# High and low parts of the sample tokens side by side in one stationary operand of w_down

**Trace summary.** One profiled execution on the slowest core, in us unless ns is written; L12 is line 12 of the kernel. 1 busy time (PEld: TensorE's weight loads), 2 busy tenths in 40 slices (PEclk: granted clock), 3 DMA queues, 4 the chain that ended last, 5 costly groups with the idle time before them and its releaser, 6 DMA issues.

```text
span 980.9 us, 17706 instructions
## 1 busy us (share of the span) xinstructions
PE 940.2 (96%) x6733; PEld 853.6 (87%) x6733; DVE 568.5 (58%) x1029; ACT 404.4 (41%) x767; POOL 221.0 (23%) x281
## 2 busy tenths in 40 slices
PE   4999999999999999899898999999999999999996
PEld 2899999998788878799786999999999997777775
DVE  4366587997565664577365566666666664113114
ACT  6333254554455434522243544455555453212112
POOL 6443243554433523132000011111111101000000
PEclk9999999999999999999999999999999999999999
DMA  7665542422200001152601222222222222232212
GB/s 220 145 177 184 130 108 56 122 66 65 53 23 2 24 23 44 50 178 91 165 18 43 66 85 86 86 78 74 83 86 86 86 86 86 65 95 72 86 65 97
DMA packets 110897, 84.58 MB, mean 86 GB/s; under 512 B 12978, under 2 KB 97850, under 8 KB 110776
## 3 DMA queue, kind: packets, MB, share of 16 engines
q1 hardware_dynamic: 104368, 65.64, 23.3%
q0 software_dynamic: 4048, 15.19, 5.5%
q10 hardware_dynamic: 2426, 2.98, 1.0%
HBM read 78.71 MB, written 7.18 MB: 88 GB/s over the span
## 4 chain that ended last, share of the span: by engine, by line
PE 84%; DVE 8%; ACT 2%; DMA 2%; issue 2%; POOL 1%; POOLq 0%; ACTq 0%; DVEq 0%; SPq 0%
PE ps L1595 23%; PE ps L1597 23%; PE ps L1596 23%; DVE yc L1244 4%; PE ps L1882 2%; PE ps L1859 2%; PE ps L1665 2%; DVE wl L1187 2%; PE ps L1819 1%; DMA page<-in_state_kv_win_dram 1%; PE ps L1630 1%; DMA raw<-in_w_out_dram 1%; PE ps L1822 1%; PE ps L1716 1%; PE ps L1825 1%
## 5 line engine op out<-in xcount | busy, mean ns | idle before, releaser
L1595 PE MATMUL ps<-z,wh 128*128 128x288 f32 x704 | 210.2, 299 | 3.3 <-DVE z L1500 3.3
L1596 PE MATMUL ps<-z,wh 128*128 128x288 f32 x704 | 209.3, 297 | 0.0
L1597 PE MATMUL ps<-z,wl 128*128 128x288 f32 x704 | 208.6, 296 | 0.0
L1187 DVE TENSOR_TENSOR wl<-raw,wh 128x1024 fp32r<-128x1024 f32 (+1 forms) x67 | 88.7, 1324 | 172.8 <-ACT wh L798 172.6
L798 ACT CAST wh<-raw 128x1024 fp32r<-128x1024 f32 (+1 forms) x67 | 69.6, 1040 | 262.6 <-PE ps L1597 256.0
L1595 PE MATMUL ps<-zh,wh 128*128 128x288 f32 (+1 forms) x560 | 174.6, 312 | 1.4 <-DVE wl L1187 1.0
L1597 PE MATMUL ps<-zh,wl 128*128 128x288 f32 (+1 forms) x560 | 166.1, 297 | 0.0
L1596 PE MATMUL ps<-zl,wh 128*128 128x288 f32 (+1 forms) x560 | 166.1, 297 | 0.0
L1595 PEld LDWEIGHTS ps<-z,wh 128*128 128x128 f32 x704 | 133.4, 189 | 3.7 <-issue 2.1
L1597 PEld LDWEIGHTS ps<-z,wl 128*128 128x128 f32 x704 | 134.0, 190 | 0.0
L1596 PEld LDWEIGHTS ps<-z,wh 128*128 128x128 f32 x704 | 133.5, 190 | 0.0
(11 more groups left out here) (282 smaller groups left out, 1580.4 us busy)
## 6 DMA issues: line engine op xcount, KB each, us to landing
raw<-in_w_up_dram SPq DMA_DIRECT2D x44, 512.0 KB, 3.8
raw<-in_w_in_dram SPq DMA_DIRECT2D x30, 512.0 KB, 4.0
raw<-in_w_down_dram SPq DMA_DIRECT2D x22, 512.0 KB, 3.6
page<-in_cache_kv_dram POOLq DMA_DIRECT2D x16, 256.0 KB, 3.0
raw<-in_w_out_dram SPq DMA_DIRECT2D x8, 512.0 KB, 3.8
x<-in_x_prompt_dram SPq DMA_DIRECT2D x4, 512.0 KB, 5.2
page<-in_state_kv_win_dram POOLq DMA_DIRECT2D x16, 128.0 KB, 2.9
raw<-in_w_in_dram SPq DMA_DIRECT2D x8, 256.0 KB, 3.4
```

The costliest lines, as they stand in the source:

```text
L1187: nc.vector.tensor_tensor(wl[:, s % 2, 0:n], raw[:, s % 2, 0:n], wh[:, s % 2, 0:n].bitcast(F32), ALU.subtract).then_inc(lo_done, 1)
L1595: nc.tensor.matmul(out, ah, bh, start=start, stop=False)
L1596: nc.tensor.matmul(out, ah, bl, start=False, stop=False)
L1597: return nc.tensor.matmul(out, al, bh, start=False, stop=stop)
```

**Timings so far.**

- median of 3 runs: 981.68 us (981.06 to 983.44)
- profiled execution, whole: 982.53 us
- its span, first to last instruction: 980.9 us
- mean granted TensorE clock over the span: 0.987
- TensorE busy: 940.2 us, 96% of the span
- VectorE, ScalarE, GpSimd busy: 58%, 41%, 23%

**Computes.**

```python
def conv_ffn(z, hist, w_up, cw, cb, w_down):
    ext = jnp.concatenate([hist, z @ w_up], 1)
    h = causal_dwconv(ext, cw, cb)
    g, v = jnp.split(h, 2, axis=-1)
    return (jax.nn.gelu(g, approximate=True) * v) @ w_down, ext[:, -(FFN_CONV_WIDTH - 1):]
...
    f, ffn_state = conv_ffn(rmsnorm(x, g_ffn_pre), ffn_hist, w_up, ffn_conv_w, ffn_conv_b, w_down)
    x = x + rmsnorm(f, g_ffn_post)
```

**Patch.** The low parts of the activations are laid out anew. `hh` and `hl` become one tensor `hp` with 1152 columns per block: 512 prompt high, 64 sample high, 64 sample low, 512 prompt low. The 128 columns in the middle are one stationary operand with the sample tokens' high parts in its first and their low parts in its last 64 columns. For the sample tile two matmuls per k row remain, this operand with the weights' high part and with their low part. Rows 0 to 63 of the bank then hold the high parts' products and rows 64 to 127 the low parts'; the product low x low, which was left out before, comes with them. Once per column half ACT copies rows 64 to 127 to SBUF and DVE adds them to rows 0 to 63 in PSUM (`join`), and only then the sample tile is squared. In the second half the tiles end in the order 0, 4, 1, 2, 3, the sample tile's last chunk directly behind the wait for that chunk. DVE writes a block's low part with two instructions, and `h_ok` counts two per block.

```diff
+ORDER = (0, 4, 1, 2, 3)
...
-        hh = at("hh", [P, FT, NT], F32R, C)
-        hl = at("hl", [P, FT, NT], F32R, C + FT * NT)
+        hp = at("hp", [P, FT, 2 * NT], F32R, C)
...
-            for i in range(TT):
-                sp.wait_ge(y_ok, i + 1)
+            for t, i in enumerate(ORDER):
+                sp.wait_ge(y_ok, t + 1)
...
-                pool.wait_ge(h_ok, i + AHEAD)
+                pool.wait_ge(h_ok, 2 * i + AHEAD)
...
-                if half == 1:
+                if i == TT - 1:
+                    act.wait_ge(low_sum, half + 1)
+                elif half == 1:
                     act.wait_ge(d_tile, i + 1)
...
             for half in range(2):
-                for i in range(TT):
+                order = ORDER if half else range(TT)
+                if half == 0:
+                    act.wait_ge(slot_used, S_DOWN + FT // 2)
+                else:
+                    act.wait_ge(low_in, 1)
+                nc.scalar.copy(fb[0:NS, TT - 1, half * 512:(half + 1) * 512], ps[NS:P, (half * TT + TT - 1) % 8, :])\
+                    .then_inc(low_up, 1)
+                for t, i in enumerate(order):
...
-                nc.vector.tensor_scalar(hh[:, bass.ds(i, 1), :], hs[:, :].unsqueeze(1), 1.0, None, ALU.mult)\
+                nc.vector.tensor_scalar(hp[:, bass.ds(i, 1), 0:NT], hs[:, :].unsqueeze(1), 1.0, None, ALU.mult)\
                     .then_inc(h_hi, 1)
                 dve.wait_ge(h_hi, i + 1)
-                nc.vector.tensor_tensor(hl[:, bass.ds(i, 1), :], hs[:, :].unsqueeze(1),
-                                        hh[:, bass.ds(i, 1), :].bitcast(F32), ALU.subtract).then_inc(h_ok, 1)
+                nc.vector.tensor_tensor(hp[:, bass.ds(i, 1), SEQ + P:2 * NT], hs[:, 0:SEQ].unsqueeze(1),
+                                        hp[:, bass.ds(i, 1), 0:SEQ].bitcast(F32), ALU.subtract).then_inc(h_ok, 1)
+                nc.vector.tensor_tensor(hp[:, bass.ds(i, 1), NT:SEQ + P], hs[:, SEQ:NT].unsqueeze(1),
+                                        hp[:, bass.ds(i, 1), SEQ:NT].bitcast(F32), ALU.subtract).then_inc(h_ok, 1)
...
+            def join(half):
+
+                bank = (half * TT + TT - 1) % 8
+                dve.wait_ge(low_up, half + 1)
+                nc.vector.tensor_tensor(ps[0:NS, bank, :], ps[0:NS, bank, :],
+                                        fb[0:NS, TT - 1, half * 512:(half + 1) * 512], ALU.add).then_inc(low_sum, 1)
+
+            join(0)
             for i in range(TT):
                 gained(i, 0, d_sq, fb, gpost2, d_ev)
...
+            join(1)
             for t in range(TT + 1):
                 if t < TT:
-                    gained(t, 1, d_sq, fb, gpost2, d_ev)
-                    mean_square(t, d_sq, rs4_pre, rs4_step)
+                    gained(ORDER[t], 1, d_sq, fb, gpost2, d_ev)
+                    mean_square(ORDER[t], d_sq, rs4_pre, rs4_step)
                 if t >= 1:
-                    add_normed(t - 1, fb, rs4, d_ev, y_ok)
+                    add_normed(ORDER[t - 1], fb, rs4, d_ev, y_ok)
...
-                        mm = three(ps[0:ROWS[i], (half * TT + i) % 8, :],
-                                   (lhs[0][:, k, i * P:i * P + ROWS[i]], lhs[1][:, k, i * P:i * P + ROWS[i]]),
+                        if i == TT - 1:
+                            planes = hp[:, k, SEQ:SEQ + P]
+                            nc.tensor.matmul(ps[:, (half * TT + i) % 8, :], planes, whc[:, s % 2, kk, :],
+                                             start=k == 0, stop=False)
+                            mm = nc.tensor.matmul(ps[:, (half * TT + i) % 8, :], planes, wlc[:, s % 2, kk, :],
+                                                  start=False, stop=k == kn - 1)
+                            continue
+                        mm = three(ps[:, (half * TT + i) % 8, :],
+                                   (hp[:, k, i * P:(i + 1) * P], hp[:, k, SEQ + P + i * P:SEQ + P + (i + 1) * P]),
                                    (whc[:, s % 2, kk, :], wlc[:, s % 2, kk, :]), k == 0, k == kn - 1)
...
                 tile_mm(1, kn // 2 - 2, 0)
-                tile_mm(1, kn // 2 - 2, 1)
+                tile_mm(1, kn // 2 - 2, 4)
                 pe.wait_ge(lo_done, s0 + kn)
-                for i in range(TT):
-                    if i >= 2:
-                        tile_mm(1, kn // 2 - 2, i)
+                tile_mm(1, kn // 2 - 1, 4).then_inc(low_in, 1)
+                tile_mm(1, kn // 2 - 1, 0).then_inc(tile_done, 1)
+                for i in range(1, TT - 1):
+                    tile_mm(1, kn // 2 - 2, i)
                     tile_mm(1, kn // 2 - 1, i).then_inc(tile_done, 1)
```

More of the change, by code:

```diff
@@ L472, in build_layer @@
         d_sq = sem("d_sq")
+        low_in = sem("low_in")
+        low_up = sem("low_up")
+        low_sum = sem("low_sum")
         rs4_pre = sem("rs4_pre")
@@ L765, in _ @@
                     ALU.mult).then_inc(h_mul, 1)
-            pool.wait_ge(h_ok, FT + AHEAD)
+            pool.wait_ge(h_ok, 2 * FT + AHEAD)
             pool.dma_start(gpost2[:, :], g_ffn_post[0].partition_broadcast(P)).then_inc(gp2_in, 16)
@@ L1162, in root4 @@
             def root4(i):
-                act.wait_ge(rs4_step, 2 * i + 2)
+                act.wait_ge(rs4_step, 2 * ORDER.index(i) + 2)
                 m = ROWS[i]
@@ L1167, in _ @@
             for half in range(2):
-                for i in range(TT):
+                order = ORDER if half else range(TT)
[6 more added lines that the diff above has]
+                for t, i in enumerate(order):
                     jk = junk2[:, i, half * 512:(half + 1) * 512] if i < 4 else junk3[:, half * 512:(half + 1) * 512]
                     square(i, half, S_DOWN + (half + 1) * (FT // 2), jk, d_sq)
-                    if half == 1 and i > 0:
-                        root4(i - 1)
+                    if half == 1 and t > 0:
+                        root4(order[t - 1])
                 if half == 1:
-                    root4(TT - 1)
+                    root4(order[TT - 1])
                 if half == 0:
@@ L1427, in gained @@
             def gained(i, half, sq, out, gain, done):
-                dve.wait_ge(sq, half * TT + i + 1)
+                dve.wait_ge(sq, half * TT + (ORDER.index(i) if half else i) + 1)
                 m = ROWS[i]
@@ L1446, in mean_square @@
                 m = ROWS[i]
-                dve.wait_ge(sq, TT + i + 1)
+                t = ORDER.index(i)
+                dve.wait_ge(sq, TT + t + 1)
                 dve.wait_ge(pre, 2)
@@ L1450, in mean_square @@
                                                ALU.mult, ALU.add).then_inc(step, 1)
-                dve.wait_ge(step, 2 * i + 1)
+                dve.wait_ge(step, 2 * t + 1)
                 nc.vector.reciprocal(ss[0:m, i:i + 1], ss[0:m, i:i + 1]).then_inc(step, 1)
@@ L1456, in add_normed @@
                 m = ROWS[i]
-                dve.wait_ge(rs, i + 1)
-                dve.wait_ge(ev, TT + i + 1)
+                t = ORDER.index(i)
+                dve.wait_ge(rs, t + 1)
+                dve.wait_ge(ev, TT + t + 1)
                 nc.vector.scalar_tensor_tensor(x1[0:m, i, :], src[0:m, i, :], rstd[0:m, i:i + 1], x1[0:m, i, :],
@@ L1980, in _, with token_major @@
                 conv_out(m)
-            def token_major(s0, kn, lhs, lhs_ok, bank4, taken, tile_done, after):
+            def token_major(s0, kn, lhs_ok, bank4, taken, tile_done, after):
                 def tile_mm(half, kc, i):
@@ L1998, in token_major @@
                         pe.wait_ge(lo_done, s + 1)
-                        pe.wait_ge(lhs_ok, 2 * kc + 2 + AHEAD)
+                        pe.wait_ge(lhs_ok, 4 * kc + 4 + AHEAD)
                         for i in range(TT):
@@ L2010, in token_major @@
                 pe.wait_ge(lo_done, s0 + kn - 1)
-                pe.wait_ge(lhs_ok, kn + AHEAD)
+                pe.wait_ge(lhs_ok, 2 * kn + AHEAD)
                 tile_mm(1, kn // 2 - 2, 0)
-                tile_mm(1, kn // 2 - 2, 1)
+                tile_mm(1, kn // 2 - 2, 4)
                 pe.wait_ge(lo_done, s0 + kn)
-                for i in range(TT):
-                    if i >= 2:
-                        tile_mm(1, kn // 2 - 2, i)
+                tile_mm(1, kn // 2 - 1, 4).then_inc(low_in, 1)
+                tile_mm(1, kn // 2 - 1, 0).then_inc(tile_done, 1)
+                for i in range(1, TT - 1):
+                    tile_mm(1, kn // 2 - 2, i)
                     tile_mm(1, kn // 2 - 1, i).then_inc(tile_done, 1)
@@ L2105, in _ @@
             pe.wait_ge(u_ev[1], 2 * FT + AHEAD)
-            token_major(S_DOWN, FT, (hh, hl), h_ok, (u_ev[1], 2 * FT + AHEAD), d_ev, d_tile, last_rows)
+            token_major(S_DOWN, FT, h_ok, (u_ev[1], 2 * FT + AHEAD), d_ev, d_tile, last_rows)
 _INS = ["x_prompt", "x_sample", "cache_kv", "state_kv_win", "state_conv", "state_ffn", "page_table",
```

**Effect.** Faster: a run takes 1.1% less time than it did.

The changed kernel took 970.19 us (median of 4 runs, 969.04 to 974.38) against 982.56 us of the kernel before on the same chip (4 runs, 981.06 to 983.65): a ratio of 0.9891, 95% interval 0.9870 to 0.9913.

A forecast was written before the change was run, and what follows sets the result against it. TensorE was taken to bound the kernel, w_down by matmul count times spacing. Terms -10.4 + 0.45 + 0.1 + 0 = -9.85 us took the median 981.68 to 971.8; weighing rivals, the forecast was 971.9 us, range 970.4 to 974.2.

The forecast's parts named there:

- What bounds w_down: In w_down no weight, bank or activation is late beyond 1.8 us at loop exit; time is matmul count times spacing.
- Term 1: Sample tile in w_down: 44 matmuls less, the rest 0.2267 us apart, chunk 6.35 instead of 6.82: -10.4 us.
- The load at nothing: Sample tile's wider weight load, 188 ns instead of 134, is covered by the matmul ahead of it: cost nothing.
- Term 2: End of w_down: TensorE reaches the wait for the last chunk's low part two products early: +0.45 us, bounds 0.3 to 0.5.
- Term 3: Change of halves in w_down: copy and join delay the bank for tile 3: +0.1 us, bounds 0 to 0.5.
- The rival that the join takes back part of the gain: Second half's first chunk, tile 3: bank 0 comes 1.5 to 2 us late, about 973.5 us; chance 7%.
- Term 4: After the last matmul: 128 rows instead of 64 and a 512 KB last store cost 0, bounds -0.4 to +0.6 us.
- Term 5: Loop over w_up: writing hl with two instructions costs 0, upper bound a second 0.76 us in each of 22 passes.
- The slower rival: Loop over w_up becomes DVE's: extra instruction costs 2.0 us per pass to break even, 988 us at 2.3; chance 4%.
- The sum: Whole kernel: -10.4 + 0.45 + 0.1 + 0 = -9.85 us, giving 971.8 from the median 981.68.

The follow-up runs named there:

- The two tries above: Changed kernel with more products ahead of the last chunk's wait: tile 1 of the chunk before (971.57 us), or the sample tile's two high-weight products (972.45 us).
- the first try: Changed kernel with tile 1 of the last chunk but one also ahead of the wait for the last chunk: 971.57 us, ratio 0.9889.
- the repetition: The changed kernel measured again, unaltered, against the kernel before: 970.89 us, ratio 0.9883.

**Why the prediction was right.**

*What bounds w_down: a count of products times their spacing.* Right, and shown both ways: 44 products less are 10.34 us (10.00 plus the stall of 0.34), 44 put back take the gain away. One reading beside it was wrong: the nines of the earlier trace rows do not say that the clock was granted in full in every slice, since a nine is 0.9 or more, and the same profile has 0.57 from 512 to 516 us. The pricing does not suffer: from 815.5 to 960 us it was granted at 1.00, before and after.

*Term 1, -10.4.* Measured -10.34; chunk 6.35 as forecast. The price for a product shape that no row showed, taken from the prompt tiles, was the right one.

*The load at nothing.* Right. A load of 134 instead of 188 ns for every second product made four of them 0.02 us longer, not shorter. The Trainium skill ("TensorE: Matmul & The Clock Gate", Part 3, what overlaps and what doesn't) ties the overlap to different row groups; every product here uses all 128 rows, and the loads (188 ns at a spacing of 0.2267 us) are hidden all the same.

*Term 2, the wait at the last chunk, +0.45.* It came where it was forecast, with 0.34, inside its bounds (0.3 to 0.5): part of the 0.16 of the earlier trace rows had been slack. The two tries above show that it is a wait for the low part alone.

*Term 3, the half's change, +0.1.* Zero. Copy (0.58) and `join` (0.61 from its start to `gained`) cost what their nearest rows said, 0.57 and 0.6, and left 0.08 of cover, 0.1 by the forecast. The rival that the join takes back part of the gain needed only 0.1 us more to begin; with three more additions it did.

*Term 4, the tail at nothing, -0.4 to +0.6.* -0.18, the large store in place of the small one: 3.15 behind the adds with a large last store (the changed kernel; also the first try), 3.35 and 3.38 with a small one (before; the sample tile last). Why the smaller store lands later, no run here shows. The cover of the second copy and `join` by 42 products was needed: without it 1.9 us appear.

*Term 5, the split write at nothing.* Right. The timeline of VectorE after, answer to the earlier trace rows:

```profile
808.69 0.69 DVE L1584 TENSOR_TENSOR hp<-hs,hp 128x512 f32 x1
...
809.43 1.22 DVE L1554 TENSOR_TENSOR wl<-raw,wh 128x1024 fp32r<-128x1024 f32 x1
...
814.94 1.23 DVE L1554 TENSOR_TENSOR wl<-raw,wh 128x1024 fp32r<-128x1024 f32 x1 [1.40 <-ACT wh L1151]
```

From the low part's first start to the next subtraction it is 0.74 instead of 0.68, the idle time of VectorE 1.40 instead of 1.56, the pass 12.80; from the memset ahead of the loop to w_down's first product it is 278.86 us before and 278.87 after. The slower rival had its mechanism and its point right: the forecast asked for 2.0 us per pass to lose all of the gain, 2.14 made the time 0.41% longer than before.

*The sum.* -9.85 forecast, -10.18 measured in w_down: 0.1 more each from the stall and the half's change, 0.2 from the tail, 0.06 less from term 1. The rest of the distance from 971.9 to 970.19, which took the time below the range, is the ground on which the forecast stood and no part of its mechanism. The first comparison's medians lie 12.37 us apart, those of the repetition 9.92 (980.81, 970.89), and the measured ratio on the median that the forecast started from is 0.9891 x 981.68 = 971.0. In the thirteen profiles with a pass of 12.80 us over w_up, w_down starts anywhere from 814.05 to 820.60. The one profile of before lost 3.1 us to half clock in two stretches ahead of w_down in which the one of after lost nothing, so the profiled pair overstates the gain by the 2.5 us that were left of it.

**What to carry to other kernels.**

Where a stage's list of TensorE waits is empty, price an edit by the number of products times the spacing of their starts, whatever part of the array they fill: two narrow operands side by side in one stationary operand then cost one product. Add work to an engine beside it only after measuring its idle time in that very place, and finish the part that needs extra steps early, under products that still run. A wait taken away near the end is worth something only if the next engine's queue is not full; look at what stands in that queue when the last tile arrives.

**What was not expected of the hardware.**

Half-clock stretches of TensorE come at different places in different executions of the same program, 0.57 or 1.00 granted in the same code, some 1.5 us for each of the two stretches shown (18.92 for 17.36, 12.22 for 10.71). The earliest and the latest start of w_down are 6.5 us apart; these two stretches make up 3.1 of that at most, and the latest start (820.60, the repetition) has both of them short. Where the rest comes from is not followed up here. The Trainium skill ("TensorE: Matmul & The Clock Gate", Part 1) calls the gate's activity window free-running, so that the same kernel shows other counts of slow matmuls from run to run, depending on where its start falls. These traces agree that it differs from run to run (0.57, 1.00), here in the middle of the kernel, behind narrow transposes and behind 2 us of standing; no run shows why the clock falls there in one execution and not in another. w_down itself repeats within 0.1 us, so a difference of a few tenths that no timing here could resolve is read there.

A product with 64 columns in the stationary operand is not faster than one with 128; it is a little slower, 0.230 against 0.2267 us from start to start, also when the two kinds alternate (0.93 us for four).
